# Weighted sums of gathered expert rows of two token tiles on TensorE instead of ScalarE and VectorE

**Trace summary.** One profiled execution on the slowest core, in us unless ns is written; L12 is line 12 of the kernel. 1 busy time (PEld: TensorE's weight loads), 2 busy tenths in 40 slices (PEclk: granted clock), 3 DMA queues, 4 the chain that ended last, 5 costly groups with the idle time before them and its releaser, 6 DMA issues. The chain is left out here.

```text
span 1470.3 us, 16988 instructions
## 1 busy us (share of the span) xinstructions
PE 1391.6 (95%) x6138; PEld 715.3 (49%) x6138; DVE 792.9 (54%) x1763; ACT 275.3 (19%) x569; POOL 163.4 (11%) x149
## 2 busy tenths in 40 slices
PE   6999999999999999999999898989999999998888
PEld 3444554454444444733333335766787855333332
DVE  3397777688666859644211227889687615111111
ACT  3311101333332210410100112111243202000000
POOL 0000010012112110021111120001011200111100
PEclk9999999999999999999989999999999999999999
DMA  9610124331313445779999994516444787999996
GB/s 383 256 52 35 58 86 143 115 115 60 141 64 142 143 172 187 276 311 419 425 422 422 423 390 189 195 58 260 166 173 175 273 320 261 420 410 413 422 415 252
DMA packets 49985, 354.50 MB, mean 241 GB/s; under 512 B 6448, under 2 KB 7600, under 8 KB 22768
## 3 DMA queue, kind: packets, MB, share of 16 engines
q1 hardware_dynamic: 42224, 332.23, 57.1%
q0 software_dynamic: 4464, 13.32, 2.4%
q10 hardware_dynamic: 3216, 7.87, 1.4%
HBM read 344.40 MB, written 8.99 MB: 240 GB/s over the span
## 5 line engine op out<-in xcount | busy, mean ns | idle before, releaser
L1378 PE MATMUL ps<-hT,ring 128*128 128x512 f32 (+1 forms) x1344 | 451.8, 490 | 1.4 <-ACT hT L2001 1.1
L1378 PEld LDWEIGHTS ps<-hT,ring 128*128 128x128 f32 x1344 | 253.3, 191 | 182.9 <-issue 159.6
L1693 PE MATMUL ps<-ring,m 128*64 128x512 f32 x424 | 191.1, 604 | 13.1 <-DMA hT<-w 3.5
L2600 DVE SCALAR_TENSOR_TENSOR spare<-ring,crow 128x1024 bf16<-128x1024 f32 x128 | 180.0, 1406 | 4.4
L1391 PE MATMUL ps<-ring,hT 128*128 128x512 f32 (+1 forms) x352 | 126.8, 520 | 0.0
L2311 POOL TENSOR_TENSOR wide<-wide,gates 128x512 f32<-128x512 f32 (+1 forms) x48 | 77.7, 1618 | 422.5 <-DVE gates L2782 422.5
L1693 PEld LDWEIGHTS ps<-ring,m 128*64 128x64 f32 x424 | 56.7, 138 | 131.8 <-issue 128.2
L1481 PE MATMUL ps<-yT,ring 128*128 128x512 f32 (+1 forms) x256 | 93.9, 489 | 1.3 <-ACT yT L2142 1.3
L1391 PEld LDWEIGHTS ps<-ring,hT 128*128 128x128 f32 x352 | 67.9, 193 | 55.6 <-issue 51.4
L2354 POOL DMA_INDIRECT m<-h_scratch,m x56 | 53.0, 946 | 344.7 <-DVE m L2436 258.1
L1564 PE MATMUL ps<-ring,wide 128*128 128x512 f32 x192 | 83.0, 593 | 1.1 <-DMA ring<-wout 1.1
(11 more groups left out here) (487 smaller groups left out, 1746.7 us busy)
## 6 DMA issues: line engine op xcount, KB each, us to landing
ring<-w SPq DMA_DIRECT2D x35, 2048.0 KB, 21.7
ring<-win SPq DMA_DIRECT2D x52, 1024.0 KB, 4.9
ring<-wmod SPq DMA_DIRECT2D x48, 1024.0 KB, 5.2
n_<-w SPq DMA_DIRECT2D x12, 2048.0 KB, 18.9
hT<-w SPq DMA_DIRECT2D x12, 2048.0 KB, 21.4
wide<-w SPq DMA_DIRECT2D x10, 2048.0 KB, 21.7
con<-w SPq DMA_DIRECT2D x6, 2048.0 KB, 21.7
ring<-wbr SPq DMA_DIRECT2D x8, 1024.0 KB, 5.0
```

The source lines that it names most:

```text
L1378: last = pe.matmul(b[:, 0:W], w[:, k, jj * P:(jj + 1) * P], hT[:, k, 0:W], start=(k == 0), stop=(k == KD - 1))
L1693: pe.matmul(ps[0:HALF, bnk, :], left[:, k, 0:HALF], even[k], start=(k == 0), stop=(k == n_k - 1), skip_group_check=True)
L2600: last = v.scalar_tensor_tensor(out=spare[:, 0, :].bitcast(BF16), in0=chunk3(cn, 2)[:, block_ % 2, :], scalar=0.5, in1=crow[:, s, :], op0= ...
```

**Timings so far.**

- median of 3 runs: 1472.49 us (1471.64 to 1476.54)
- the profiled execution: 1471.92 us, span 1470.3 us
- mean granted TensorE clock: 0.984
- busy: TensorE / its weight loads: 1391.6 us (95%) / 715.3 us (49%)
- busy: VectorE / ScalarE / GpSimd: 792.9 us (54%) / 275.3 us (19%) / 163.4 us (11%)
- boundary of the layers: about 885 to 930 us of the span, slices 25 and 26 of 40

**Task.**

```python
def hier_moe(h, w_rg, b_rg, w_re, b_re, w1, w3, w2):
    ...
    # gi: best of 4 groups, top_i: best 2 of its 4 experts, top_p: their weights
    e_a = (gi[:, None] * EXP_PER_GROUP + top_i).reshape(-1)
    w_a = top_p.reshape(-1)
    ...
    def expert_block(args):
        xblk, e = args
        u = jax.nn.silu(xblk @ w1[e]) * (xblk @ w3[e])
        return u @ w2[e]
    ...
    y = jax.ops.segment_sum(yb.astype(jnp.float32) * buf_w[:, None], buf_tok, num_segments=T)
    return y.astype(h.dtype).reshape(shp)

# in each layer l; in layer 0 for the context tokens too:
x = x + g2 * hier_moe(h2, w_rg[l], b_rg[l], w_re[l], b_re[l], w1[l], w3[l], w2[l])
```

**Modification.** For tiles 0 and 1 the weighted sum of the two gathered rows is taken out of ScalarE and VectorE. Once the choices are known, VectorE builds four 128x128 diagonal matrices (two choices, two tiles) with the weights on the diagonal. At the boundary TensorE multiplies the gathered rows by these diagonals and accumulates them in the bank in which the tile's mixing stands, between `mix` and the side product, so that `mixgate` and `xup2` handle everything in one go. Tiles 2 and 3 stay as they were.

```diff
--- before.py
+++ after.py
@@ -718,6 +718,7 @@
         quarter_uT = gth[:, 0, 0:128]
         side_y = gth[:, 1, :]
         side_gate, side_part = gtmp[0:HALF, 0, :], gtmp[0:HALF, 1, :]
+        early_diagonal = gtmp[:, :, 256:512].rearrange("p q (t n) -> p q t n", t=2)
         ct = gtmp[:, 0, 0:KD * 32]
         mr = sb("mr", [P, 2, 512])
         side_act, side_up_part = mr[0:HALF, 0, :], mr[0:HALF, 1, :]
@@ -1160,7 +1161,8 @@
 
                     old, (engine, last) = CHUNKS[b]
                     if old == ("w1", 0):
-                        sp.wait_ge(early_summed, TILES)
+                        sp.wait_ge(tensor_done, tensor("mixside", 0, 1, 1))
+                        sp.wait_ge(early_summed, TILES - 2)
                     elif old[0] in experts_weights:
                         counted = PAIRS if with_side(old[1]) else (old[1] + 1) * PAIRS
                         sp.wait_ge(last_reader(old[0], old[1]), counted)
@@ -1574,6 +1576,11 @@
                 elif kind == "mixside":
                     t, half = rest
                     pe.wait_ge(side_y_ready, PAIRS)
+                    if t < 2:
+                        pe.wait_ge(y_gathered[t], 32)
+                        for q, rows_ in enumerate((first_early_rows, early_rows)):
+                            pe.matmul(b, early_diagonal[:, q, t, :], rows_[:, t, half * 512:half * 512 + 512], start=False,
+                                      stop=False, skip_group_check=True)
                     at = slice(HALF * half, HALF * half + HALF)
                     last = pe.matmul(b, side_mixing[at, t, :], side_y[at, :], start=False, stop=True, skip_group_check=True)
                     last.then_inc(tensor_done, 1)
@@ -2276,9 +2283,8 @@
                         side_parts(PAIRS - 1)
                         turned_u(PAIRS - 1)
                         side_up_part_of(PAIRS - 1)
-                        early_scaling((0,))
                         last_result()
-                        early_scaling((1, 2, 3))
+                        early_scaling((2, 3))
                     with act.If(count > fits(l)):
                         if side:
                             act.wait_ge(y_low, PAIRS)
@@ -2533,10 +2539,10 @@
             def early(t):
 
                 one, two = first_early_rows[:, t, :], early_rows[:, t, :]
-                v.wait_ge(early_scaled, t + 1)
+                v.wait_ge(early_scaled, t - 1)
                 v.scalar_tensor_tensor(out=two, in0=two, scalar=early_weight[:, 1, t:t + 1], in1=one,
                                        op0=ALU.mult, op1=ALU.add).then_inc(early_summed, 1)
-                v.wait_ge(early_summed, t + 1)
+                v.wait_ge(early_summed, t - 1)
                 link(v.tensor_tensor(two, two, gbc[:, t // 2, :], ALU.mult))
                 return v.tensor_tensor(x[:, t, :], x[:, t, :], two, ALU.add)
 
@@ -3168,7 +3174,12 @@
                                                     op0=ALU.is_lt, op1=ALU.mult))
                         link(v.tensor_tensor(early_at, ry, early_kept, ALU.mult))
                         v.tensor_copy(early_row, early_at)
-                        v.tensor_tensor(early_weight, pw, early_kept, ALU.mult).then_inc(early_known, 1)
+                        link(v.tensor_tensor(early_weight, pw, early_kept, ALU.mult))
+                        for q in range(2):
+                            for t in range(2):
+                                last = v.tensor_scalar(early_diagonal[:, q, t, :], ident, early_weight[:, q, t:t + 1], None,
+                                                       ALU.mult)
+                        last.then_inc(early_known, 1)
                         link(v.tensor_scalar(place_more, rk, float(HALF), float(MORE_AT), ALU.is_ge, ALU.mult))
                         link(v.scalar_tensor_tensor(out=main_local, in0=ex, scalar=float(HALF), in1=rk, op0=ALU.mult, op1=ALU.add))
                         link(v.scalar_tensor_tensor(out=main_local, in0=main_local, scalar=float(P * (PAIRS - 1)), in1=place_more,
@@ -3227,11 +3238,9 @@
                         side_hidden(e)
                         result(e)
                         side_turned_back(e)
-                        link(early(0))
                         v.wait_ge(side_down_done, e + 1)
                         v.wait_ge(side_y_stored, e * 64)
                         v.tensor_copy(side_y, ps[:, 7, :]).then_inc(side_y_ready, 1)
-                        link(early(1))
 
                     def pieces_of(bnk, at, n):
                         v.wait_ge(rows_spread, l + 1)
```

**Forecast.** VectorE was taken to set the pace at the end of layer 0's experts; 6.4 us later less 1.6 of clock gives plus 4.8, mostly passed on: 1477.0 us, 8 times in 10 between 1472.8 and 1479.8.

**After the run.** The edit hardly moved the run time (+0.34%).

The changed kernel takes 1477.57 us (median of 9 runs, 1475.54 to 1480.20) where the kernel before takes 1472.90 us (9 runs, 1469.60 to 1476.57). The ratio is 1.0034 with a 95% interval of 1.0022 to 1.0047, so it is slower by 5.0 us, between 3.2 and 6.9.

The account below looks back on a forecast made before the run.

Parts of the forecast that it names:

- VectorE's passes for tile 0 cost nothing, those for tile 1, 3.8 us, are on the path: End of layer 0's experts: tile 0's three VectorE passes ran in a gap; tile 1's, 3.8 us, are on the path.
- A tile takes TensorE about 7.4 us, where it took 2.97: Layer boundary: four full products take 3.6 to 3.8 us, separated side products about 0.8 more; a tile about 7.4.
- The add of tile 1 ends 6.4 us later: VectorE's add of tile 1 at the layer boundary ends at 901.9 us instead of 895.5, 6.4 later.
- The transposes behind it get most of their clock back, 1.6 us: Next layer's transposes: TensorE's idle stretch ahead shrinks from 5 to about 3 us, giving back 1.6 us.
- The diagonals, built on VectorE long before the boundary, are hidden: About 1.2 us of VectorE, 220 us earlier, where TensorE is over 90% busy, should be hidden.
- What follows passes most of it on, plus 4.8 us in all: After the layer boundary: the sum is plus 4.8 us, and the chain that follows passes most of it on.
- the term for the clock: Transposes at the layer boundary: minus 1.6 us from a higher granted clock after a shorter TensorE idle stretch.
- that for the two tiles: Mixing of tiles 0 and 1 on TensorE at the layer boundary: the add of tile 1 ends 6.4 us later.
- The strongest way to another outcome: Not slower, 1472.8 us: transposes get the whole clock and the last layer's transfer-bound expert stage swallows the rest.

**Why the change made the kernel slower, as forecast, and which step of the forecast missed.**

The main cause is that the weighted sums cost TensorE, for which VectorE now waits, more than VectorE had spent on the path. On TensorE a tile of the mixing went from 2.97 to 7.65 us, so two tiles cost 9.4 us more; on VectorE only the three passes of tile 1, 3.8 us, had stood on the path. With the eight products left out and all else of the change kept, the kernel took 1469.68 us, 0.9984 of the kernel before (0.9972 to 0.9996); with them it takes 1.0034 (1.0022 to 1.0047). The same shows at VectorE's add of tile 1 to `x`, on which the next norm waits: it ended 10.41 us after the first mixing in the kernel before, 8.79 with the work taken from VectorE and no products added, and 17.43 with the products. So the products cost 8.6 us there, and sparing VectorE was worth 1.6.

Point by point:

- *VectorE's passes for tile 0 cost nothing, those for tile 1, 3.8 us, are on the path.* Right for tile 0: with only tile 1 moved, the next layer's first projection came 2.0 us later than before, counted from the first mixing; moving tile 0 as well brought 4.7 us more, the full growth of a tile on TensorE, with nothing saved in return. Of tile 1's 3.8 us only 1.6 could be won, since without them VectorE waits for TensorE's mixing (2.31 us ahead of the gates of tile 0 and 0.30 ahead of those of tile 1). The forecast's sum did not use the 3.8, so this did not touch it.
- *A tile takes TensorE about 7.4 us, where it took 2.97.* Nearly right, 7.65: the four products took 3.73 us (1.81 and 1.92), within the forecast 3.6 to 3.8, and the two side products 2.10 us apart instead of 1.06 together, so their parting cost 1.0 and not 0.8. The Trainium skill, "TensorE: Matmul & The Clock Gate", Part 3, has it that products on different row groups of the array run at the same time; the trace agrees for the adjacent side products (64 partitions each), and shows that it ends when a product on all 128 partitions is put between them. To issue all four products of a tile ahead of its two side products would keep these together; no run tried it.
- *The add of tile 1 ends 6.4 us later.* It ended 7.0 us later, the same small misses added up over two tiles.
- *The transposes behind it get most of their clock back, 1.6 us.* This step failed. The forecast took a shorter idle stretch of TensorE ahead of them, 3 us instead of 5, to be enough. It was 2.67 us, and the granted clock still fell, to 0.57 in the microsecond from 907 us and to 0.50 in the two behind it, with the transposes begun at 906.65. They took 5.48 us where they had taken 5.81, so 0.3 us came back. With the stretch filled by three products whose results are not used they took 3.90 us at a clock of 1.00, in both profiles of that kernel; without the fill they took 5.48 and 5.44, and 5.47 behind a stretch of 2.67 us with only tile 1 moved. The Trainium skill, on the same page under "Why this matters for your kernels", warns that idle gaps between bursts of matmuls return the clock to its lower level. The trace agrees that a gap does this, and here one of 2.67 us was enough, shorter than those that the Trainium skill warns of.
- *The diagonals, built on VectorE long before the boundary, are hidden.* Right. They took 0.87 us of VectorE at 667 us, and TensorE was busy all of the 20 us from 660 to 680, before and after.
- *What follows passes most of it on, plus 4.8 us in all.* At the first projection of layer 1 the delay was 6.7 us and not 4.8, and it stood at 6.9 us still at the last product with the token mixers' branch weights, 300 us on (310.7 us after the first mixing in two profiles of the changed kernel, 303.8 before). The time rose by 4.7 us between the medians and by 5.0 by the ratio, 3.2 to 6.9. That this equals the forecast sum is in part luck: the term for the clock was too large by 1.3 us and that for the two tiles too small by 0.6, so that 6.7 us of delay reached layer 1, of which the time kept 4.7 to 5.0; the interval holds the sum and the delay alike. Where the rest went is not shown.

The strongest way to another outcome, that the transposes get the whole clock and the transfer-bound expert stage of layer 1 swallows the rest of the delay, did not come about. Whether that stage takes up one or two microseconds stays open: from that product to the last add of the kernel it took 277.8 us in the profile before, and 279.0 and 277.1 in two profiles of the same changed kernel, so single profiles can't show it.

**What to carry to other kernels.**

Work moved to another engine can land on the path there: read the start-to-start time of the step on both engines, count of the removed passes only those that ended a wait, and only up to where the other engine is waited for (1.6 of 3.8 us here), and count in full what is added to the engine that is now waited for. A moved tile whose old work stood in a gap brought only the cost here (4.7 us); and a product put between two that ran side by side cost their pairing too (1.0 us a tile). Don't book a gain of clock because an idle stretch gets shorter; look whether a stretch of the new length keeps the clock elsewhere in the trace.

**What the runs showed of the hardware that was not expected.**

- An idle stretch of 2.67 us on TensorE, behind 18 us of unbroken products (885.64 to 903.98 us), was followed by half clock (0.50, or 1.2 GHz) from 907 to past 910 us, and the transposes behind it were slow in both profiles of the changed kernel (5.48 and 5.44 us). In the first of them the clock stood at 1.00 through the whole idle stretch and at the start of the transposes, and fell only then. In the kernel before it had fallen inside the longer idle stretch of 5.01 us (0.61 from 896 to 898 us, with no product running).
- Single falls of the clock elsewhere come and go between executions of the same kernel: in the kernel with the idle stretch filled, 1110 to 1120 us stood at 0.83 in one profile and at 1.00 in the next, 1240 to 1250 us likewise. In the profile with the two falls the 1.6 us gained by filling the idle stretch were gone by 1195 us; in the other, without them, the lead was 2.2 us there (308.5 against 310.7).
